# State-space heads with channel-major outputs, computed two at a time

## What was changed

The heads are computed in pairs. x is now the weight (128 tokens by 64 channels) and the decay matrix `E` (256 columns) is what moves, so the two heads of a pair fill the upper and the lower 64 partitions of one accumulator of channels by tokens. z is projected with channels on the partitions too, 256 columns moving where it was 512; the convolved x is kept in channel layout (`x_chan`) beside its turned copy. Skip and gate follow that layout. The group norm needs a sum over channels, which now lie on the partitions: GpSimd squares, VectorE adds two chunks, TensorE adds over partitions with a matrix of ones and so leaves the sum in all 128 partitions (`y_mean`), ScalarE takes the root, VectorE the reciprocal of a tile of 128x256 and multiplies (`y_scale`). ScalarE and VectorE then make the high and the low operand (`y_cast`, `y_low`). `turn_group`, the `bn_stats` statistics and GpSimd's skip product are gone. In the attention layer some waits now cover both heads of a pair, and the split of one unit is moved forward.

```diff
 # ScalarE
-                        act.activation(silz[:, :, (z - 1) * U:(z + 1) * U], pg[:, b:b + 2, :], ACT.Silu) \
-                            .then_inc(z_ready, 1)
+                        act.activation(silz[:, 2 * z - 2:2 * z + 2, :].rearrange("p (b c) t -> p b (c t)", b=2),
+                                       pg[:, b:b + 2, :], ACT.Silu).then_inc(z_ready, 1)
...
-                        act.wait_ge(head_done, h - 3)
+                        act.wait_ge(head_done, h // 2 * 2 - 2)
...
-            link(squares(SG - 2))
-            turn_banks("y", COL["ssm_norm"], None, 0, 1)
-            link(squares(SG - 1))
...
+            def y_root(g):
+                act.wait_ge(y_msum, g + 1)
+                if g >= 4:
+                    act.wait_ge(y_scaled, 2 * g - 6)
+                else:
+                    act.wait_ge(head_done, SH - 2)
+                act.activation(y_rstd(g), y_bank(g), ACT.Sqrt, bias=lnb[:, 0:1], scale=1.0 / U).then_inc(y_std, 1)
+            def y_cast(g):
+                for c in range(2):
+                    j = 2 * g + c
+                    act.wait_ge(y_scaled, j + 1)
+                    act.activation(op_hi[:, j, :], yT(g)[:, c, :], ACT.Identity,
+                                   scale=pcol[:, COL["ssm_norm"] + j:COL["ssm_norm"] + j + 1]).then_inc(y_hi, 1)
+            link(act.activation(part[:, 0:1], lnb[:, 0:1], ACT.Sqrt))
+            y_root(0)
+            y_root(1)
+            y_cast(0)
+            y_cast(1)
             for n in range(DI // U):
                 split(U_SSM_OUT + n + 2)
                 if n + 2 < SG:
-                    turn_banks("y", COL["ssm_norm"], None, n + 2, n + 3)
+                    y_root(n + 2)
+                    y_cast(n + 2)
 # VectorE
+            def y_square_sum(g):
+                dve.wait_ge(y_sq, 2 * g + 2)
+                q = y_square(g)
+                dve.tensor_tensor(q[:, 0, :], q[:, 0, :], q[:, 1, :], ALU.add).then_inc(y_sqsum, 1)
+            def y_scale(g):
+                dve.wait_ge(y_std, g + 1)
+                link(dve.reciprocal(y_rstd(g), y_rstd(g)))
+                for c in range(2):
+                    dve.tensor_tensor(yT(g)[:, c, :], yT(g)[:, c, :], y_rstd(g), ALU.mult).then_inc(y_scaled, 1)
+            def y_low(g, c0=0, c1=2):
+                for c in range(c0, c1):
+                    j = 2 * g + c
+                    dve.wait_ge(y_hi, j + 1)
+                    dve.scalar_tensor_tensor(out=op_lo[:, j, :], in0=yT(g)[:, c, :],
+                                             scalar=pcol[:, COL["ssm_norm"] + j:COL["ssm_norm"] + j + 1],
+                                             in1=op_hi[:, j, :].bitcast(F32), op0=ALU.mult,
+                                             op1=ALU.subtract).then_inc(y_ready, 1)
...
-            group_norm(0, 1)
+            y_scale(0)
+            y_low(0, 0, 1)
             y_add(SG - 1)
+            y_low(0, 1, 2)
+            y_square_sum(SG - 2)
             y_gate(SG - 1)
...
+            y_scale(1)
+            y_low(1)
             for n in range(DI // U):
                 if n < DI // U - 1:
                     split(U_SSM_OUT + n + 2)
+                if n == 0:
+                    y_square_sum(SG - 1)
                 if n + 2 < SG:
-                    turn_banks("y", COL["ssm_norm"], n + 2, n + 3)
+                    y_scale(n + 2)
+                    y_low(n + 2)
 # TensorE
-                elif n > DT_AT:
-                    project_wide(u, z % 2, (z // 2 % 2 * 2, z // 2 % 2 * 2 + 1))
                 else:
+                    if n > DT_AT:
+                        bank = pg[:, z % 4, :]
                     project(u, bank, fresh="ln2_0" if n == 0 else None)
...
-                    for i_, (a, st) in enumerate(terms):
-                        ins = pe.matmul(acc[:, g % 2, lt * U + e0:lt * U + e0 + HD], E[:, h % 4, a, :],
-                                        xs[:, st, h * HD:(h + 1) * HD], start=i_ == 0, stop=i_ == 1)
+            def y_pair(h):
+                g, c = h // GH, h % GH // 2
+                pe.wait_ge(m_ready, h + 2)
+                if c == 0 and g >= 2:
+                    pe.wait_ge(y_added, 2 * (g - 1))
+                for f in (h, h + 1):
+                    p0 = (f % 2) * HD
+                    for st in range(TT):
+                        ins = pe.matmul(acc[p0:p0 + HD, g % 2, c * T:c * T + T], xs[:, st, f * HD:(f + 1) * HD],
+                                        E[:, f % 4, 2 * st:2 * st + 2, :].rearrange("p a n -> p (a n)"),
+                                        start=st == 0, stop=st == 1)
+                    ins.then_inc(head_done, 1)
+            def y_mean(g):
+                pe.wait_ge(y_sqsum, g + 1)
...
+                pe.matmul(y_bank(g), one_col.broadcast_to([P, P]), y_square(g)[:, 0, :], start=True,
+                          stop=True).then_inc(y_msum, 1)
...
+            for h in range(0, SH, 2):
+                if h + 4 < SH:
+                    if h % GH == 0:
+                        cb(h // GH + 1)
+                    diff(h + 4)
...
+                y_pair(h)
+                if h + 5 < SH:
+                    diff(h + 5)
...
             for n in range(DI // U - 1):
                 u = U_SSM_OUT + n
                 take(u)
-                pe.wait_ge(xt_ready, TURN_BANK["y"] + n + 1)
                 for i in range(8):
-                    if n == 0 and i == 2:
-                        turn_group(1)
+                    if n == 0 and i < 2:
+                        pe.wait_ge(y_added, 2 * (SG - 1 + i))
+                    if i % 4 == 0:
+                        pe.wait_ge(y_ready, 2 * n + i // 4 + 1)
                     if i == 4 and n + 2 < SG:
-                        turn_group(n + 2)
+                        y_mean(n + 2)
                     ins = output_part(u, 2 * n, i, n == 0, False)
```

More of the change, by code:

```diff
@@ L86 @@
 HG_FFN = [2 * G1 + i * G2 for i in range(2 * DEPTH)]
-TURNS = ["x", "ln1_0", "ln2_0", "y", "ln1_1"] + [f"{s}_{l}" for l in range(DEPTH) for s in ("ffn1", "mix", "ffn2")]
-TURN_CHUNKS = [DI // P if n == "y" else KC for n in TURNS]
+TURNS = ["x", "ln1_0", "ln2_0", "ln1_1"] + [f"{s}_{l}" for l in range(DEPTH) for s in ("ffn1", "mix", "ffn2")]
+TURN_CHUNKS = [KC for n in TURNS]
 TURN_BANK = {n: sum(TURN_CHUNKS[:i]) // 2 for i, n in enumerate(TURNS)}
-NORM_PARTS = [0 if n == "x" or n[:3] in ("ffn", "mix") and n != "ffn1_0" else SG if n == "y" else 1 + KC // 2 for n in TURNS]
+NORM_PARTS = [0 if n == "x" or n[:3] in ("ffn", "mix") and n != "ffn1_0" else 1 + KC // 2 for n in TURNS]
 LN_NAMES = ["ln1_0", "ln2_0", "ln1_1", "ffn1_0"]
@@ L203, in two_blocks @@
         w_lo = sb("w_lo", [P, RING, UN], F32R)
+        with nc.sbuf_tensor("x_front", [P, 8, 2, T], F32), nc.sbuf_tensor("x_chan", [P, DI // P, T], F32) as x_chan:
+            pass
         op = sb("op", [P, 16, 2, T], F32R)
@@ L295, in two_blocks @@
         xs = cv(TT, DI)
-        silz = cv(TT, DI)
+        silz = cv(DI // P, T)
         ssd_at = cv.at
@@ L299, in two_blocks @@
         over = Carve(ssd_at)
-        xsT = over(2, 2, T)
         conv_sum = over(2, 2, T)
@@ L305, in two_blocks @@
         d_skip = cv(SH)
+        d_chan = cv(DI // P)
         a_col = cv(1)
@@ L311, in two_blocks, with xT, yT, y_square @@
         dt_v, dt_a = h32[0:64, 0:T], h32[0:64, T:2 * T]
[L312 to L316, removed]
+        def xT(j):
+            return x_chan[:, j, :]
+        def yT(g):
+            return silz[:, 2 * g:2 * g + 2, :]
+        def y_square(g):
+            return xs[:, :, g * U:g * U + U]
+        def y_rstd(g):
+            return E[:, g // 2 % 2, 2 * (g % 2):2 * (g % 2) + 2, :].rearrange("p a n -> p (a n)")
+        def y_bank(g):
+            return pg[:, g % 4, 0:T]
         scrap = [turn_buf[:, 0, :, :], turn_buf[:, 1, :, :]] + \
@@ L523, in two_blocks @@
         y_added = sem("y_added")
-        y_stat = sem("y_stat")
-        y_moved = sem("y_moved")
         y_sq = sem("y_sq")
+        y_sqsum = sem("y_sqsum")
+        y_msum = sem("y_msum")
         y_std = sem("y_std")
+        y_scaled = sem("y_scaled")
+        y_hi = sem("y_hi")
+        y_ready = sem("y_ready")
         lam_in = sem("lam_in")
@@ L677, in _ @@
                     load(U_SSM + n, v_ssm[:, :, c:c + 64], width=KC * 64)
-                elif n > DT_AT:
-                    z = n - DT_AT - 1
-                    load(U_SSM + n, half_rows(v_ssm, z // 2 * 2 * U, z % 2))
                 else:
@@ L787, in _, with y_squares @@
             rows_load(2)
-            pool.wait_ge(g_ready, 1)
-            pool.wait_ge(decay_turned, 1)
+            def y_squares(g, c):
+                pool.wait_ge(y_gated, g + 1)
+                pool.tensor_tensor(y_square(g)[:, c, :], yT(g)[:, c, :], yT(g)[:, c, :], ALU.mult).then_inc(y_sq, 1)
             pool.wait_ge(small_in, 64)
[L792 to L808, removed]
+            for i in range(2):
```

(138 more changed lines are left out.)

## The computation

```python
def mamba2_bidir_mixer(x, w_in, conv_w, conv_b, dt_bias, a_log, d_skip, norm_w, w_out):
    zxbcdt = x @ w_in
    z, xbc, dt = jnp.split(zxbcdt, [SSM_D_INNER, SSM_D_INNER + SSM_CONV_DIM], axis=-1)
    xbc = jax.nn.silu(depthwise_conv_centred(xbc, conv_w, conv_b))
    xs, bm, cm = jnp.split(xbc, [...], axis=-1)
    ...
    y_f = ssd_chunked(xs, dt_f, a_neg[0], bm, cm)
    y_b = flip(ssd_chunked(flip(xs), flip(dt_b), a_neg[1], flip(bm), flip(cm)))
    y = (y_f + y_b).astype(x.dtype) + xs * d_skip[:, None]
    y = y.reshape(bsz, t, SSM_D_INNER) * jax.nn.silu(z)
    yg = y.astype(jnp.float32).reshape(bsz, t, SSM_GROUPS, SSM_D_INNER // SSM_GROUPS)
    yg = yg * lax.rsqrt(jnp.mean(jnp.square(yg), -1, keepdims=True) + RMS_EPS)
    y = yg.reshape(bsz, t, SSM_D_INNER).astype(x.dtype) * norm_w
    return y @ w_out
```

## The kernel as it stood

| what | us |
|---|---|
| median of 3 runs (1731.09 to 1731.47) | 1731.44 |
| the profiled execution, its own time | 1731.71 |
| its span in the trace | 1729.7 |
| TensorE busy | 1700.7 (98%) |
| VectorE busy | 1175.8 (68%) |
| ScalarE busy | 922.0 (53%) |
| GpSimd busy | 297.4 (17%) |
| heads, 461 to 515: TensorE / VectorE / ScalarE / GpSimd busy of 54.00 | 53.65 / 36.20 / 42.43 / 32.90 |

### One profiled run, no edit

One profiled execution on the slowest core, in us unless ns is written; L12 is line 12 of the kernel. 1 busy time (PEld: TensorE's weight loads), 2 busy tenths in 40 slices (PEclk: granted clock), 3 DMA queues, 4 the chain that ended last, 5 costly groups with the idle time before them and its releaser, 6 DMA issues.

```text
span 1729.7 us, 25208 instructions
## 1 busy us (share of the span) xinstructions
PE 1700.7 (98%) x9713; PEld 1459.0 (84%) x9721; DVE 1175.8 (68%) x1565; ACT 922.0 (53%) x1269; POOL 297.4 (17%) x162
## 2 busy tenths in 40 slices
PE   8989999999999999999999999999999999999999
PEld 8768888899888788878888978888888889878887
DVE  5877656778475775577666886666666667857665
ACT  4664444546674544465446666444554456664443
POOL 6003000575250130010000830000000006500000
PEclk9999999999999999999999999999999999999999
DMA  9425755556405575536554533655465555425662
GB/s 279 156 83 179 234 188 181 164 160 195 147 1 163 172 234 187 182 125 215 194 191 149 195 98 122 218 187 186 156 208 188 192 184 160 144 98 195 194 194 97
DMA packets 204268, 293.83 MB, mean 170 GB/s; under 512 B 6474, under 2 KB 169776, under 8 KB 204192
## 3 DMA queue, kind: packets, MB, share of 16 engines
q1 hardware_dynamic: 201072, 285.56, 50.7%
q0 software_dynamic: 2688, 6.47, 1.4%
q10 hardware_dynamic: 432, 0.75, 0.1%
HBM read 291.71 MB, written 1.05 MB: 169 GB/s over the span
## 4 chain that ended last, share of the span: by engine, by line
PE 86%; DVE 6%; ACT 5%; issue 1%; DMA 1%; POOL 1%; SPq 0%; ACTq 0%; DVEq 0%; POOLq 0%
PE acc L2079 30%; PE pg L2153 13%; PE pg L2157 13%; PE pg L2079 12%; PE pg L2156 6%; PE pg L2154 6%; PE acc L2617 1%; DVE w_lo L1384 1%; ACT w_hi L852 1%; DMA w_raw<-in_attn_w_in 1%; PE pg L2604 1%; ACT op L867 1%; PE pg L2719 1%; ACT arena L1054 1%; PE pg L2199 1%
## 5 line engine op out<-in xcount | busy, mean ns | idle before, releaser
L1384 DVE TENSOR_TENSOR w_lo<-w_raw,w_hi 128x2048 fp32r<-128x2048 f32 x231 | 540.1, 2339 | 163.9 <-ACT w_hi L852 163.8
L852 ACT CAST w_hi<-w_raw 128x2048 fp32r<-128x2048 f32 x269 | 513.0, 1908 | 64.5 <-PE pg L2079 28.3
L2079 PE MATMUL acc<-w_hi,op 128*128 128x512 f32 x1600 | 517.5, 393 | 1.7 <-DVE op L2009 1.6
L2153 PE MATMUL pg<-op,w_hi 128*128 128x512 f32 x960 | 382.8, 399 | 6.6 <-DVE op L1422 1.8
L2157 PE MATMUL pg<-op,w_hi 128*128 128x512 f32 x960 | 380.2, 396 | 0.0
L2079 PEld LDWEIGHTS acc<-w_hi,op 128*128 128x128 f32 x1600 | 300.4, 188 | 66.9 <-issue 7.4
L2079 PE MATMUL acc<-w_lo,op 128*128 128x512 f32 x800 | 311.5, 389 | 0.0
L752 POOL TENSOR_TENSOR w_lo<-w_raw,w_hi 128x2048 fp32r<-128x2048 f32 x38 | 175.2, 4617 | 682.6 <-DVE w_lo L1384 630.3
L2156 PE MATMUL pg<-op,w_lo 128*128 128x256 f32 x960 | 268.0, 279 | 0.0
L2154 PE MATMUL pg<-op,w_lo 128*128 128x256 f32 x960 | 266.8, 278 | 0.0
L2079 PE MATMUL pg<-op,w_hi 128*128 128x256 f32 x1184 | 222.3, 286 | 2.9 <-DVE op L1422 1.2
(11 more groups left out here) (342 smaller groups left out, 1702.3 us busy)
## 6 DMA issues: line engine op xcount, KB each, us to landing
w_raw<-in_mlp_w SPq DMA_DIRECT2D x64, 1024.0 KB, 5.3
w_raw<-in_ffn_w_gate SPq DMA_DIRECT2D x44, 1024.0 KB, 5.3
w_raw<-in_ffn_w_up SPq DMA_DIRECT2D x44, 1024.0 KB, 5.3
w_raw<-in_ffn_w_down SPq DMA_DIRECT2D x44, 1024.0 KB, 4.8
w_raw<-in_ssm_w_in SPq DMA_DIRECT2D x24, 1024.0 KB, 5.4
w_raw<-in_w_in SPq DMA_DIRECT2D x20, 1024.0 KB, 5.0
w_raw<-in_attn_w_in SPq DMA_DIRECT2D x8, 1024.0 KB, 10.3
w_raw<-in_ssm_w_out SPq DMA_DIRECT2D x8, 1024.0 KB, 4.9
```

What stands on the lines that cost most here:

```text
L852: act.copy(w_hi[:, u % RING, :], w_raw[:, u % RING, :]).then_inc(hi_ready, 1)
L1384: dve.tensor_tensor(w_lo[:, s, :], w_raw[:, s, :], w_hi[:, s, :].bitcast(F32), ALU.subtract) \
L2079: ins = pe.matmul(psum, l, r, start=first and i == 0, stop=last and i == 2)
L2153: pe.matmul(bank, hi, joined, start=k == 0, stop=False)
```

## Measured

The edit hardly moved the run time (+0.38%).

The changed kernel takes 1737.74 us (median of 6 runs, 1737.48 to 1738.18); the kernel before took 1731.37 us beside it. The ratio is 1.0038, 95% interval 1.0027 to 1.0049: about 6.4 us slower. The profiled execution took 1737.48 us with a span of 1735.7 us; the granted clock was 1.00.

The account below looks back on a forecast made before the run. TensorE was taken to bound the heads, and a closed chain of ScalarE and VectorE the output projection. Terms: -5.5 + 2.5 - 0.5 + 12.5 + 1 = +10, so 1741.5 us, range 1734 to 1747.

Parts of the forecast that it names:

- a chain through two in-order queues: Output projection: ScalarE's split, VectorE's split, reciprocal, scale and casts close on themselves, about 7.9 us a unit; TensorE needs 5.8.
- The reciprocal: Output projection's group norm: over 256 columns it should take 1.7 to 2.1 us, with 2.0 in the chain.
- The wait per unit: Output projection: six units wait 2.1 us each, 12.5 us lost.
- The heads: State-space heads: paired products bring 1.55 us a head instead of 1.73, 5.5 us saved.
- The narrower z projection: z projection: costs 0.3 us a unit by the timeline, 2.5 us in all.
- The moved split in attention: Attention layer: moving one split forward may save 0.5 us.
- The first unit of the output projection: Start of the output projection: 1 us later, by the same reciprocal.
- the sums over partitions: Output projection: the transposes that go and the sums that come nearly cancel.

## Review

### Why the prediction was right on the sign and the range, and where its sum was off

It said slower, 1741.5 us with 1734 to 1747 as the range; measured were 1737.74 us. The main cause is the one it named: in the output projection the state-space mixer's new group norm closes a chain through two in-order queues. ScalarE may begin the next weight split only after the casts of this group, the casts wait for VectorE's reciprocal and scale, and those stand behind VectorE's own split, which waits for ScalarE's. With the reciprocal at 1.75 us one round takes 7.18 us; TensorE needs 5.91 us a unit. TensorE waited at the start of six of the eight units, 6.5 us in all by its records, and the projection grew from 47.14 to 54.65 us. Two runs show it from two sides: with a plain copy in place of the reciprocal the kernel took 1727.2 us, and with the group norm's root, reciprocal and scale merely placed ahead of the weight splits in their queues it took 1727.9 us, 9.9 us less than the changed kernel and 3.5 us less than the kernel before.

Point by point:

- The reciprocal. The prediction drew 1.7 to 2.1 us from tiles of 8 and 12 elements (205 and 230 ns) and put 2.0 into the sum. It measured 1746 ns; the slope of these two rows alone, 6.25 ns an element, gives 1755. The Trainium skill, "VectorE: DVE Perf Modes", section "Walkthrough: the 8-slice pipeline in each mode", describes Reciprocal as an iterative divide with a repeat count of 8. The trace agrees in kind: a copy of the same tile took 286 ns (median of eight), a sixth.
- The wait per unit, 2.1 us in the prediction, was the mis-sized term. The round is 7.18 us and not 7.9: the reciprocal is 0.25 shorter than the 2.0 put in, the two casts together take 0.81 from the first one's start to the next split instead of 0.95 (a figure that its rows do not show for ScalarE; it is twice the 477 ns of VectorE's low operand), and a hand-over from one engine to the next shows as 0.02 us in the chain, where the sum had some 0.35 a round for all of them. TensorE's unit is 5.91 instead of 5.8. That leaves some 1.3 us a round, of which the records show 1.0 as TensorE's idle time. The projection cost 7.5 us and not 12.5.
- A cost that the sum did not have: the layer norm behind the projection came 1.9 us later, since the delayed round pushed VectorE's split of the next perceptron's weights in front of the norm's first pass. With root, reciprocal and scale placed ahead of the splits this stretch went from 6.79 back to 4.88 us, so it belongs to the same chain. Together they are 9.4 us of loss.
- The heads were to win 5.5 us at 1.55 us a head, since TensorE would no longer hold every head back and a pair's exponentials would wait for an older pair's product by way of GpSimd's sum and VectorE's product. The traces show 3.7 us at 1.60. The products did shrink as the attention layer's own paired form had suggested (33.1 to 17.5 us busy), and the exponentials do wait for an older pair's product, 0.53 or 0.65 us for nearly every pair on top of ScalarE's 2.60. But the way there was named wrongly: TensorE is still busy in 45.47 of 48 us, it waited for VectorE ahead of a product in one place only (0.7 us), and by the trace the product comes late because TensorE first makes the next heads' exponents, which wait for ScalarE. No run took this apart, nor how much is due to the wait covering both heads.
- The narrower z projection was to cost 2.5 us; from its first product to the first of the heads it takes 47.02 us (408.91 to 455.93) instead of 44.76 (410.18 to 454.94), 2.26 more. This and the gain in the heads rest on the traces alone; neither part was undone by itself.
- The moved split in attention was to save 0.5 us; put back alone it cost 1.9 us of time and 1.5 us in its own stretch.
- The first unit of the output projection was to start 1 us later because of the reciprocal. It did not: 5.55 us from the last exponential before, 5.61 after. The reciprocal does cost about that there (with a plain copy in its place it was 4.49 us), so the rest of the way became as much shorter, a gain that the sum did not have: before, the first unit waited for VectorE's gate of the last group, and now it waits for the low operand of the first group.
- That the sums over partitions cost TensorE about what the transposes had cost was right: the pace without a wait is 5.92 us a unit, and it was 5.91 before (526.70 to 532.61 from one group's transposes to the next). With the better order the whole projection took 46.76 us, against 47.14 before.

The losses were put at 16 us where the traces show 11.7, and the gains at 6 where they show 5.0; with the 0.75 us of the later blocks the time came out 3.8 us under the sum and inside the range. That it came so near is in part luck: the layer norm's 1.9 us, which the sum did not have, made up for part of the 5.0 us by which the waits were put too high.

### What to carry to other kernels

When two in-order queues hand work to each other, add up the loop and not the busy time of each: here no engine was full (in the 54.65 us of the stage TensorE was busy for 48.2 and VectorE for 43.5), and yet a round through both took 7.18 us against the 5.91 us that TensorE needed. A step that needs neither of the two splits, such as this reciprocal, belongs ahead of them in the queue, where it fills time that is spent waiting. A late stage can also push its last housekeeping (here the next layer's weight split) into the stage behind it, so the price is larger than the waits inside the stage (here by 1.9 us).

### What the runs showed of the hardware

VectorE's reciprocal of a 128x256 tile takes 1.75 us, six times the 0.286 us of a copy and four times the 0.42 us of a multiplication of two such tiles.

The two heads of a pair have weights of 128x64 each and fill different halves of the partitions of one accumulator. The Trainium skill, "TensorEngine Tiling (Array Packing)", section "Key Properties", says that different tiles can load weights and multiply in parallel. No run here shows it: all four records of one head stand ahead of those of the other, the pair's eight records take 1.09 us, 0.137 us each, just as attention's 32 records of the same form take 4.4 us, and alternating the two halves was not tried.
